# Cached-value pages of a decode attention: weighted and summed by TensorE in four column tiles instead of by VectorE and GpSimd, with four page buffers instead of two

## The edit

- The page is no longer multiplied and added elementwise. For each pair of pages TensorE does four float32 matmuls into the four 32-row tiles of bank 7: tile 2a+b takes page a of the pair and half b of its columns (four heads, 512 columns). The weights are 32 columns of `prob` (the page's 8 heads and what follows), so rows hold all 8 heads and the wanted ones are picked later. Eight pairs accumulate, at steps 36 to 43.
- At step 44 VectorE multiplies the bank by a constant selecting mask into `v_heads`; at step 45 four two-column matmuls collect it.
- Four page buffers (`late_pages`, where `qb` and `v_acc` lay, and `pages`), fetched by GpSimd directly after the key pages; a pair is fetched again once TensorE is done with the pair that lay there.
- Banks are moved: prompt scores to bank 7, a part of the decay sums to the first half of bank 5, turned GLA keys to its second half, with the waits that this needs.

```diff
-KEY_STEPS, VALUE_STEPS = [16 + 14 * j // PAGES for j in range(PAGES)], [34 + 10 * j // PAGES for j in range(PAGES)]
+KEY_STEPS, VALUE_STEPS = [16 + 14 * j // PAGES for j in range(PAGES)], range(36, 36 + PAGES // 2)
...
+    tile, row = r // OWN, r % OWN
+    for b in range(2):
+        k[:, K_HALF + b] = tile % 2 == b
+    for c in range(4):
+        k[:, K_HEAD + c] = row == 4 * (tile % 2) + c
...
-    qb, v_acc = tile("qb", TK0, H * P), tile("v_acc", TK0 + H * P * 4, H * P)
+    qb, late_pages, v_heads = tile("qb", TK0, H * P), tile("late_pages", TK0, 2, H * P), tile("v_heads", TK0 + 2 * H * P * 4, 4, P)
...
-    s_raw, prob = new("s_raw", PAGES, H), new("prob", PAGES, H)
+    s_raw, prob = new("s_raw", PAGES, H), new("prob", PAGES + 3, H)
...
+        def value_buffer(j):
+
+            return late_pages[:, j % 4, :] if j % 4 < 2 else pages[:, j % 4 - 2, :]
...
             def fetch_values(j):
 
-                if j >= 2:
-                    pool.wait_ge(S("vp_used"), j - 1)
+                if j >= 4:
+                    pool.wait_ge(S("vp_used"), j // 2 - 1)
+                elif j >= 2:
+                    pool.wait_ge(S("kp_used"), PAGES)
                 else:
-                    pool.wait_ge(S("kp_used"), PAGES)
-                pool.indirect_dma_start(pages[:, j % 2, :], None, io["vc"], bass.IndirectOffsetOnAxis(ap=idx[:, j:j + 1], axis=0)
-                                        ).then_inc(S(f"value_in{j % 2}"), 16)
+
+                    pool.wait_ge(S("kp_weighted"), PAGES)
+                    pool.wait_ge(S("q_ps"), 4)
+                pool.indirect_dma_start(value_buffer(j), None, io["vc"], bass.IndirectOffsetOnAxis(ap=idx[:, j:j + 1], axis=0)
+                                        ).then_inc(S(f"value_in{j % 4}"), 16)
...
+            for j in range(4):
+                fetch_values(j)
             pool.wait_ge(S("lf_done"), 1)
             pool.dma_start(io["o_lf"], lf[:, 2, OTH:T]).then_inc(S("stored"), 16)
             pool.wait_ge(S("pan_evac"), H)
             pool.dma_start(io["o_k"].rearrange("p (a b) -> p a b", a=H), kT[:, :, OTH:T]).then_inc(S("k_out"), 16)
-            for j in range(2):
+            for j in range(4, PAGES):
                 fetch_values(j)
-            for j in range(PAGES):
-
-                pool.wait_ge(S("vp_weighted"), j + 1)
-                page = pages[:, j % 2, :]
-                ins = pool.tensor_tensor(v_acc, v_acc, page, ALU.add) if j else pool.tensor_copy(v_acc, page)
-                ins.then_inc(S("vp_used"), 1)
-                pool.wait_ge(S("vp_used"), j + 1)
-                if j + 2 < PAGES:
-                    fetch_values(j + 2)
...
-            def weigh_values(j):
-
-                dve.wait_ge(S(f"value_in{j % 2}"), 16 * (j // 2 + 1))
-                dve.wait_ge(S("p_ready"), 1)
-                page = pages[:, j % 2, :].rearrange("p (h d) -> p h d", h=H)
-                tt(page, page, col(prob[:, j, :]).broadcast_to([P, H, P]), ALU.mult).then_inc(S("vp_weighted"), 1)
...
                 elif w == 44:
+
+                    dve.wait_ge(S("vp_used"), PAGES // 2)
+                    tt(v_heads, bank[7][:, :].rearrange("p (c d) -> p c d", c=4), col(kst[:, K_HEAD:K_HEAD + 4]).broadcast_to([P, 4, P]), ALU.mult
+                       ).then_inc(S("v_heads"), 1)
...
-                    out = bank[5][:, NP_ * g:NP_ * g + NP_]
+                    out = bank[7][:, NP_ * g:NP_ * g + NP_]
...
+            def weigh_values(m):
+
+                if m == 0:
+                    pe.wait_ge(S("p_ready"), 1)
+                    pe.wait_ge(S("sc_max"), 1)
+                    pe.wait_ge(S("pads"), 3)
+                for a in range(2):
+                    j = 2 * m + a
+                    pe.wait_ge(S(f"value_in{j % 4}"), 16 * (j // 4 + 1))
+                for a in range(2):
+                    j = 2 * m + a
+                    weights = prob.rearrange("p j h -> p (j h)")[:, H * j:H * j + OWN]
+                    for b in range(2):
+                        rows = slice(OWN * (2 * a + b), OWN * (2 * a + b) + OWN)
+                        last = mm(bank[7][rows, :], weights, value_buffer(j)[:, 512 * b:512 * b + 512], start=m == 0, stop=m == PAGES // 2 - 1)
+                last.then_inc(S("vp_used"), 1)
+
             def decay_sums(h):
                 if h:
                     pe.wait_ge(S("e_exp"), h)
+                else:
+                    pe.wait_ge(S("qr_done"), 4)
+                if h >= 2:
+                    pe.wait_ge(S("kfT_sb"), h - 1)
...
-                    last = mm(bank[7][:, 0:NP_], g_tok[:, k, P * h:P * h + P], decay[:, k, E_END:E_ALL], start=k == 0, stop=k == 1)
+                    last = mm(bank[5][:, 0:NP_], g_tok[:, k, P * h:P * h + P], decay[:, k, E_END:E_ALL], start=k == 0, stop=k == 1)
...
+                pe.wait_ge(S("e_exp"), min(h + 2, GH))
                 for k in range(2):
-                    last = pe.transpose(bank[5][:, P * k:P * k + P], kf[:, P * k:P * k + P], ident)
+                    last = pe.transpose(bank[5][:, 256 + P * k:256 + P * k + P], kf[:, P * k:P * k + P], ident)
...
                 elif w == 45:
                     pe.wait_ge(S("l_part"), 1)
-                    pe.wait_ge(S("e_exp"), GH)
-                    pe.wait_ge(S("vp_used"), PAGES)
-                    mm(bank[7][:, P + H:P + 2 * H], ones, l_part, start=True, stop=True)
-                    for h in range(H):
-                        last = mm(bank[7][:, 256 + h:257 + h], v_acc[:, P * h:P * h + P], ones[:, 0:1], start=True, stop=True)
+                    pe.wait_ge(S("v_heads"), 1)
+                    mm(bank[7][:, 264:264 + H], ones, l_part, start=True, stop=True)
+                    for c in range(4):
+                        last = mm(bank[7][:, 256 + 2 * c:258 + 2 * c], v_heads[:, c, :], kst[:, K_HALF:K_HALF + 2], start=True, stop=True)
                     last.then_inc(S("od_ps"), 1)
+                if w in VALUE_STEPS:
+                    weigh_values(VALUE_STEPS.index(w))
```

More of the change, by code:

```diff
@@ L131 @@
 K_ID, K_ONE, K_LATER, K_PAGES, K_ROW, K_EPS = 0, P, 2 * P, 3 * P, 3 * P + 2 * PAGES, 3 * P + 2 * PAGES + 1
-K_ALL = K_EPS + 1
+K_HEAD, K_HALF = K_EPS + 1, K_EPS + 5
+K_ALL = K_HALF + 2
 def shared_constants():
@@ L426, in _ @@
             pool.memset(gg17, 1.0).then_inc(S("pads"), 1)
+            pool.memset(prob[:, PAGES:, :], 0.0).then_inc(S("pads"), 1)
             def add_blocks(squares):
@@ L493, in _ @@
             for i in range(2):
-                if i:
-                    pool.wait_ge(S("mem_used"), 1)
+                pool.wait_ge(S("mem_used" if i else "vp_used"), i or PAGES // 2)
                 pool.dma_start(mem_raw.rearrange("p a c t -> p (a c t)"), io["mem_fm"][:, ITEM * i:ITEM * (i + 1)]).then_inc(S("mem_in"), 16)
@@ L610, in head_decay @@
                 act.activation(eall[:, 0:E_END], bank[3][:, 0:E_END], ACT.Exp, scale=1.0 / 16.0)
-                act.activation(eall[:, E_END:E_ALL], bank[7][:, 0:NP_], ACT.Exp, scale=1.0 / 16.0).then_inc(S("e_exp"), 1)
+                act.activation(eall[:, E_END:E_ALL], bank[5][:, 0:NP_], ACT.Exp, scale=1.0 / 16.0).then_inc(S("e_exp"), 1)
             def turned_keys(h):
                 act.wait_ge(S("kfT_ps"), h + 1)
-                act.activation(flat(kfT[:, h]), bank[5][:, 0:256], copy).then_inc(S("kfT_sb"), 1)
+                act.activation(flat(kfT[:, h]), bank[5][:, 256:512], copy).then_inc(S("kfT_sb"), 1)
             act.dma_start(flat(gains), io["gains"]).then_inc(S("head_in"), 16)
@@ L682, in prompt_turn @@
                     act.wait_ge(S("s_sub"), 1)
-                    act.activation(prob, s_raw, ACT.Exp)
+                    act.activation(prob[:, 0:PAGES, :], s_raw, ACT.Exp)
                     act.activation(w_new, w_new, ACT.Exp).then_inc(S("p_ready"), 1)
@@ L999, in prompt_turn @@
                             key_page(j)
-                for j in range(PAGES):
-                    if VALUE_STEPS[j] == w:
-                        weigh_values(j)
                 if w == 34:
                     dve.wait_ge(S("qr_done"), 5)
-                    softmax_max(0, bank[5], True)
+                    softmax_max(0, bank[7], True)
                 elif w == 36:
@@ L1025, in prompt_turn @@
                     dve.wait_ge(S("p_ready"), 1)
-                    dve.tensor_reduce(l_part, prob.rearrange("p j h -> p h j"), AX.X, ALU.add).then_inc(S("l_part"), 1)
+                    dve.tensor_reduce(l_part, prob[:, 0:PAGES, :].rearrange("p j h -> p h j"), AX.X, ALU.add).then_inc(S("l_part"), 1)
                 elif w == 44:
+                    dve.wait_ge(S("vp_used"), PAGES // 2)
+                    tt(v_heads, bank[7][:, :].rearrange("p (c d) -> p c d", c=4), col(kst[:, K_HEAD:K_HEAD + 4]).broadcast_to([P, 4, P]), ALU.mult
+                       ).then_inc(S("v_heads"), 1)
                     dve.wait_ge(S("fox_hi"), 1)
@@ L1033, in prompt_turn @@
                     dve.wait_ge(S("v_kept"), H)
```

(13 more changed lines are left out.)

## The computation

```python
def fox_sample(q, k_new, v_new, logf_new, k_past, v_past, logf_past):     # one new token, T = 1
    ...
    s_past = jnp.einsum('bthd,bshd->bhts', q, k_past) * scale
    s_past = s_past + cq[..., None] + tail.transpose(0, 2, 1)[:, :, None, :]
    ...
    p = jax.nn.softmax(jnp.concatenate([s_past, s_new], axis=-1), axis=-1)
    return (jnp.einsum('bhts,bshd->bthd', p[..., :P], v_past)             # the part that the change touches
            + jnp.einsum('bhts,bshd->bthd', p[..., P:], v_new))

# around it, per layer:
x = x + concat(fox(x), gla(x)) @ w_out          # w_in before, 256 prompt tokens need k and v of all tokens
x = x + cross_attn(rmsnorm(x), memory) 
x = x + swiglu(rmsnorm(x))
# cached pages: k_past, v_past = cache[page_table], 16 pages for each decode token
```

## Baseline

| | |
|---|---|
| time, median of 3 runs | 881.49 us (879.19 to 882.06) |
| span of the profiled execution, slowest core | 876.2 us (all cores 870.5 to 876.2) |
| busy in the span: TensorE / VectorE / ScalarE / GpSimd | 688.1 / 679.5 / 505.7 / 197.3 us |
| GpSimd adding value pages (L485) | 46.2 us, 15 adds of 3082 ns |
| VectorE weighting value pages (L843) | 25.6 us, 16 products of 1602 ns |
| mean DMA rate | 285 GB/s |

### One profiled run, no edit

How to read it: one execution, slowest core, us unless ns; L and a number is a source line. 1 busy time by engine, 2 the same in 40 slices (tenths; PEclk the granted TensorE clock), 3 DMA queues, 4 the chain that set the end, 5 groups by cost and what they waited for, 6 DMA issues and landing times.

```text
span 876.2 us, 9323 instructions; the slowest of 8 cores (870.5 to 876.2 us)
## 1 busy us (share of the span) xinstructions
PE 688.1 (79%) x3727; PEld 521.6 (60%) x3727; DVE 679.5 (78%) x545; ACT 505.7 (58%) x460; POOL 197.3 (23%) x104
## 2 busy tenths in 40 slices
PE   1399998699968998599797788788777677866663
PEld 0288887679968897477595445445444343433332
DVE  4967598977674778976846899999888887867775
ACT  5264654335422326466555978778676776656664
POOL 5503388752757640600000000000000000000000
PEclk9999999799979889899897899999899998999997
DMA  8689988778646547799979999999999999999990
GB/s 270 232 264 301 333 275 260 260 170 265 238 166 240 166 153 236 252 329 328 345 256 306 326 331 347 345 331 335 337 346 338 332 341 343 338 326 344 347 332 19
DMA packets 38213, 249.90 MB, mean 285 GB/s; under 512 B 4669, under 2 KB 4813, under 8 KB 10582
## 3 DMA queue, kind: packets, MB, share of 16 engines
q1 hardware_dynamic: 32346, 228.66, 78.2%
q0 software_dynamic: 5536, 20.41, 6.9%
q10 hardware_dynamic: 288, 0.25, 0.1%
HBM read 247.56 MB, written 1.74 MB: 285 GB/s over the span
## 4 chain that ended last, share of the span: by engine, by line
DMA 31%; PE 24%; DVE 23%; ACT 8%; POOL 7%; issue 6%; ACTq 0%; SPq 0%; DVEq 0%; POOLq 0%
DMA raw<-weights_dram 23%; DVE lo L804 14%; ACT whi L539 6%; PE bank L1157 4%; PE bank L1186 4%; PE bank L1158 4%; PE bank L1187 4%; PE bank L1188 4%; DMA pages<-kc_dram,idx 4%; POOL v_acc L485 3%; DMA pages<-vc_dram,idx 3%; DVE xl L938 2%; DVE ml L886 1%; POOL more_pages L472 1%; DMA kst<-kst_dram 1%
## 5 line engine op out<-in xcount | busy, mean ns | idle before, releaser
L804 DVE TENSOR_TENSOR lo<-raw,whi 128x2048 fp32r<-128x2048 f32 x211 | 490.8, 2341 | 109.8 <-ACT whi L539 108.5
L539 ACT ACTIVATE whi<-raw 128x2048 fp32r<-128x2048 f32 x211 | 400.8, 1910 | 188.4 <-DMA raw<-weights_dram 69.4
L1157 PE MATMUL bank<-whi,xa 128*98 128x512 f32 x528 | 230.9, 437 | 79.4 <-DVE lo L804 73.3
L1158 PE MATMUL bank<-lo,xa 128*98 128x512 f32 x528 | 222.2, 421 | 0.0
L1157 PEld LDWEIGHTS bank<-whi,xa 128*98 128x98 f32 x528 | 93.7, 177 | 146.1 <-DVE lo L804 110.5
L1186 PE MATMUL bank<-xh,whi 128*128 128x258 f32 x448 | 135.2, 302 | 16.5 <-DVE lo L804 13.0
L1187 PE MATMUL bank<-xl,whi 128*128 128x258 f32 x448 | 131.8, 294 | 0.0
L1188 PE MATMUL bank<-xh,lo 128*128 128x258 f32 x448 | 131.8, 294 | 0.0
L1158 PEld LDWEIGHTS bank<-lo,xa 128*98 128x98 f32 x528 | 94.1, 178 | 33.0
L1186 PEld LDWEIGHTS bank<-xh,whi 128*128 128x128 f32 x448 | 90.7, 202 | 20.4 <-DVE lo L804 19.9
L1157 PE MATMUL bank<-whi,hid_t 128*98 128x512 f32 x176 | 73.9, 420 | 32.8 <-DVE lo L804 32.6
(11 more groups left out here) (283 smaller groups left out, 674.6 us busy)
## 6 DMA issues: line engine op xcount, KB each, us to landing
raw<-weights_dram SPq DMA_DIRECT2D x212, 1024.0 KB, 18.4
x_raw<-x_fm_dram SPq DMA_DIRECT2D x4, 516.0 KB, 13.6
mem_raw<-mem_fm_dram POOLq DMA_DIRECT2D x2, 1024.0 KB, 7.8
cc<-cc_dram SPq DMA_DIRECT2D x1, 1153.0 KB, 11.3
s<-s_dram SPq DMA_DIRECT2D x1, 512.0 KB, 12.2
o_sts_dram<-s POOLq DMA_DIRECT2D x1, 512.0 KB, 3.1
cmk<-cmk_dram SPq DMA_DIRECT2D x1, 512.0 KB, 9.7
cmv<-cmv_dram SPq DMA_DIRECT2D x1, 512.0 KB, 10.6
```

The source lines that it names most:

```text
L539: act.activation(whi[:, w % HIS, :], raws[slot_of(w)], copy).then_inc(S("w_hi"), 1)
L804: tt(los[s], raws[s], whi[:, w % HIS, :], ALU.subtract).then_inc(S("w_split"), 1)
L1157: mm(out, stationary, whi[:, hs, lo:lo + 512], start=start, stop=False)
L1158: return mm(out, stationary, los[s][:, lo:lo + 512], start=False, stop=stop)
```

## Expected

Value panels, paced by page fetches and VectorE, were to become bound by TensorE: 94 us of work plus 15 us for eight groups, 109 against 119 us, so 10 us less; predicted 871 us, range 862 to 879 us.

## Timing with the edit

Change in run time: -1.6%.

The changed kernel takes 867.02 us (median of 4 runs, 866.59 to 869.36) against 881.36 us (879.19 to 882.06) of the kernel before: a ratio of 0.9841, with a 95% interval of 0.9812 to 0.9871, so 14.3 us less. All times are of fast runs; two of the experiments had one slow run each, with one die at a clearly lower clock (899.7 and 886.0 us), which is left out of their medians.

The account below looks back on a forecast made before the run.

Parts of the forecast that it names:

- the waits for pages and the engines: Value panels, 212 to 331 us: paced by page fetches and VectorE, which waits 28.7 us for pages; TensorE idle 14.7 us.
- a few us in VectorE, no longer slowed by GpSimd: Value panels: a possible further gain of a few us in VectorE, given no term in the forecast sum.
- The gain reaches the end: Behind 380 us: DMA engines work at share 0.94 on weights whose loads just start earlier, so the 10 us should remain.
- Price of a group: Value panels: each of eight new groups of four matmuls costs TensorE 1.9 us with gaps, 15 us in all.
- the tiles overlap: New groups: four column tiles run side by side, as 8 passes of 256 columns took 0.64 us; 1.1 us estimated at 512.
- 0.7 to 0.8 us of gaps: Around each new TensorE group: idle time added to its 1.1 us, making 1.9 us a group.
- TensorE's 104.3 us of busy time: Value panels: busy 104.3 of 119 us at granted clock 0.89, so roughly 94 us of work at full clock.
- some waits between steps will stay: Value panels after the change: some waits between steps remain, with no size given.
- 94 + 15 = 109: Value panels: TensorE work at full clock plus eight groups gives 109 us against 119, 10 us less.
- The rival: Value panels: tiles don't overlap, 33 us plus 6 of gaps, stretch 133 us, kernel about 895 us; slower overall had chance 0.07.

## Review

### Why the prediction was right, and which of its terms were off

The forecast was 871 us, 10 us less than before; measured were 867.0 us against 881.4.

**The cause.** Before the change the value panels were paced by a chain that went from page to page: a page was fetched into one of two buffers only when the page two before it had been multiplied by VectorE and added by GpSimd. VectorE stood 28.7 us before products, and the splits and the GLA products that TensorE needs stood behind them in its program. The 12 weight items 36 to 47 (from VectorE's split of item 36 to that of item 48, the stretch) took 107.9 us (median of the cores), though TensorE's work in them is some 85 us at full clock (84.6 us on a core that was granted 1.00, in the run with four buffers and no adds); the rest was 12.8 us of idle and a granted clock of 0.895. With the change the same items take 95.4 us, TensorE busy for 94.2 of them at a clock of 1.00 (medians). That is 12.5 us, against 14.3 of the whole; between the slowest cores it is 9.7 us, as the slowest core of the changed kernel had a clock of 0.97.

**Two parts, and neither does it alone.** With the four buffers alone, VectorE and GpSimd still doing the work, the kernel took 873.7 us (0.9929 of before, the items 99.3 us). With TensorE doing the work from two buffers it took 875.3 us (0.9961, the items 103.7 us), for now TensorE itself waited for pages, up to 2 us at a group. Both together: 867.0 us (0.9841). The forecast named both, the waits for pages and the engines, but did not divide the gain between them; by itself each part brings less than a half. The moves of PSUM banks, which belong to the change too, were not tried apart; with the old banks, four buffers and no adds TensorE was never idle, so the gain does not need them.

**What moving the work to TensorE removed** was above all GpSimd's adds. With four buffers and the adds, splits of 2.28 us took up to 4.5 us, products of 1.22 averaged 2.0, and VectorE was busy for 87 of 99 us. With four buffers and no adds, VectorE still making all 16 products, the same items took 86.1 us, TensorE never idle, and the kernel 859.9 us. So the products that VectorE no longer makes were no limit by themselves. The forecast had this as "a few us in VectorE, no longer slowed by GpSimd"; it is worth up to 13.2 us of the stretch once the pages come in time, and had no term in the sum.

**The gain reaches the end, as forecast.** Behind the stretch the DMA engines work at a share of 0.94 in both kernels, and the part from item 48 to item 210 took 539.2 us before and 536.1 after (medians of the cores). These 3 us are not explained: the same part took between 534.8 and 540.7 us in the four experiments, in which nothing was changed there.

**Price of a group: the busy time was right, the gaps were not.** This is the step that failed. The forecast took 1.1 us for a group of four column tiles with 512 columns, from a group with 256 columns, and it measured 1.06 us; the tiles overlap, as the step said. But it added 0.7 to 0.8 us of gaps, 15 us for eight groups. They come from two idle entries around the smaller group (0.33 and 0.41 us), and these stand in the timeline of the weight loads, not in that of the matmuls, which run on without a break there:

```profile
190.67 0.64 PE L1302 MATMUL bank<-kT,q_fm 128*32 128x256 f32 x8
191.24 0.70 PE L1299 MATMUL bank<-cc,lf_rep 128*128 128x256 f32 x2
...
190.67 0.16 PEld L1302 LDWEIGHTS bank<-kT,q_fm 128*32 128x32 f32 x8 [0.33 <-issue]
191.24 0.30 PEld L1299 LDWEIGHTS bank<-cc,lf_rep 128*128 128x128 f32 x2 [0.41 <-issue]
```

The new group has such entries too (0.17 and 0.84 us) and no gap between matmuls, and leaving six groups out shortened the stretch by 6.0 us between cores of full clock: 1.0 us each, 8 us for eight. The term was nearly twice too large. The Trainium skill ("TensorEngine Tiling (Array Packing)", section "Key Properties") says that a change of tiling mode drains TensorE. No run here shows such a drain: the group starts 0.31 us after the start of the transposes before it, while their record still runs, and the 1.0 us of a group holds whatever a drain may cost.

**What the sum left out made up for it, by luck.** The forecast scaled TensorE's 104.3 us of busy time by the clock to 94 us, for the 119 us of its window, and that was nearly right: on core 5 of the changed kernel, at full clock, TensorE is busy for 103.5 us there, 95.5 without the 8 us of the groups. But the sum had no term for idle time ("some waits between steps will stay") nor for a clock below full. On the slowest core the window of 109 us is 95.5 + 8 us of groups + 2.4 of idle + 3.1 lost at half clock, where the forecast said 94 + 15 = 109. The total was right to the microsecond with terms that were not: 7 us too much in the groups, 7 us too little in the others.

**The rival** (four tiles one after the other, 895 us) is excluded by the 1.06 us of a group: 8 passes of 512 columns one after the other would take over 4 us, at twice the 0.26 us of a full-width pass of 256 columns.

### What to carry to other kernels

A wait that one engine makes in its program order is paid by whatever stands behind it: ask first whether more buffers remove the wait, and then whether the engine that frees the buffer is itself the slow step. Here the buffers alone gave less than half and the new engine alone a quarter, because each left the other's limit in place; try the parts apart before crediting one. When a chain of VectorE and GpSimd work is replaced, count also what their operations cost each other, and read gaps from the timeline of the matmuls: an idle entry of the weight loads costs nothing while matmuls run.

### What the runs showed of the hardware

- A VectorE operation with two SBUF inputs and a GpSimd add hold each other up until the first has ended: 4.50 us in place of 2.28 when the add was first, 4.38 in place of about 2.4 when the split was first. The busy time of VectorE rose from 77 to 87 us when pages came sooner, with no work added to it.
- Four float32 matmuls of 512 columns in four 32-column tiles, 8 passes, take 1.06 us together at a granted clock of 1.00, and 1.94 us at 0.50 (core 4 of the changed kernel, at 277.23 us).
- The granted clock can stand at 0.81, between the levels 0.50 and 1.00 (1.2 and 2.4 GHz), although TensorE never idles. In the run with the buffers alone it was so on four of the eight cores (2, 3, 6 and 7), from before the stretch and through nearly all of it; a window of core 3:

```profile
225.00:240.00 15.00, 15.00 (x115) 14.53 (x114) 12.28 (x24) 5.89 (x10) 9.85 (x5) 0.81 0.45 153
```

What it costs is less than the share says. A matmul of the panels (258 columns) starts 133 ns after the one before it at 0.81 (first two lines, eight apart, core 3 of that run), 120 ns at 1.00 (next two, eight apart, its core 4) and 215 ns at 0.50 (last two, six apart, core 4 of the changed kernel):

```profile
225.13 0.30 PE L1196 MATMUL bank<-xh,whi 128*128 128x258 f32 x1
226.20 0.30 PE L1198 MATMUL bank<-xh,lo 128*128 128x258 f32 x1
...
217.78 0.28 PE L1196 MATMUL bank<-xh,whi 128*128 128x258 f32 x1
218.74 0.28 PE L1198 MATMUL bank<-xh,lo 128*128 128x258 f32 x1
...
281.46 0.42 PE L1189 MATMUL bank<-xl,whi 128*128 128x258 f32 x1
282.75 0.42 PE L1189 MATMUL bank<-xl,whi 128*128 128x258 f32 x1
```

So in the panels TensorE is a tenth slower there, not a fifth. For the stretch the four cores at 0.81 took 96.8 to 99.6 us, with hardly an idle moment, and the others, at 0.91 to 0.95 and with 4.7 to 6.0 us of idle, 96.3 to 100.0: the lower clock cost nothing that can be seen in the stretch of this kernel, where VectorE is busy for 87 to 92 us of them. In the run with two buffers two such cores took 110 us against 99 to 104 on the others. What brings the clock to 0.81 is not shown by these runs.
